# Scores times tokens from high and low fp32r parts, with half of the evacuations on VectorE

**Profiler page.** One profiled execution on the slowest core, in us unless ns is written; L12 is line 12 of the kernel. 1 busy time (PEld: TensorE's weight loads), 2 busy tenths in 40 slices (PEclk: granted clock), 3 DMA queues, 4 the chain that ended last, 5 costly groups with the idle time before them and its releaser, 6 DMA issues.

```text
span 520.2 us, 7000 instructions; the slowest of 8 cores (496.1 to 520.2 us)
## 1 busy us (share of the span) xinstructions
PE 507.1 (97%) x2560; PEld 319.6 (61%) x2560; DVE 264.7 (51%) x500; ACT 217.2 (42%) x374; POOL 80.1 (15%) x53
## 2 busy tenths in 40 slices
PE   6999999999999999999999999999999999999994
PEld 4586566565676666668776565666668883333342
DVE  2864477444665356287544863756853106534322
ACT  3732455322332272468222232767466323442222
POOL 2021121111122111123121121230300000000000
PEclk9888888888888899999999999999999999999999
DMA  8998676676555877545488999999979999999993
GB/s 225 316 340 285 173 211 196 200 214 182 159 170 151 272 217 222 157 139 160 124 249 252 301 329 314 274 330 336 324 210 321 338 298 314 333 335 309 335 336 105
DMA packets 39730, 130.78 MB, mean 251 GB/s; under 512 B 4305, under 2 KB 8657, under 8 KB 39442
## 3 DMA queue, kind: packets, MB, share of 16 engines
q1 hardware_dynamic: 35008, 125.36, 76.5%
q10 hardware_dynamic: 4690, 4.99, 3.6%
HBM read 130.07 MB, written 0.26 MB: 251 GB/s over the span
## 4 chain that ended last, share of the span: by engine, by line
PE 95%; DVE 2%; ACT 1%; issue 1%; POOL 1%; DVEq 0%; POOLq 0%; ACTq 0%
PE bank L699 37%; PE bank L610 37%; PE bank L623 4%; PE bank L707 2%; PE bank L833 2%; PE bank L812 2%; PE bank L823 1%; PE bank L826 1%; PE bank L867 1%; PE bank L850 1%; PE bank L835 1%; PE bank L773 1%; PE bank L764 1%; PE bank L752 1%; PE bank L758 1%; PE bank L677 1%
## 5 line engine op out<-in xcount | busy, mean ns | idle before, releaser
L578 POOL TENSOR_TENSOR w_lo<-raw,w_hi 128x1024 fp32r<-128x1024 f32 x31 | 77.2, 2492 | 287.3 <-ACT w_hi L903 287.3
L610 PE MATMUL bank<-h_hi,w_hi 128*128 128x512 f32 (+1 forms) x264 | 109.9, 416 | 0.0
L610 PE MATMUL bank<-h_lo,w_hi 128*128 128x512 f32 (+1 forms) x264 | 106.0, 402 | 0.0
L610 PE MATMUL bank<-h_hi,w_lo 128*128 128x512 f32 (+1 forms) x264 | 106.0, 401 | 0.0
L969 ACT ACTIVATE btmp<-bank 64x512 f32<-64x512 f32 (+1 forms) x52 | 29.9, 583 | 123.7 <-PE bank L699 123.1
L699 PE MATMUL bank<-raw,own_st 128*64 128x512 f32 (+1 forms) x288 | 80.1, 643 | 0.2 <-DVEq L1457 0.2
L610 PEld LDWEIGHTS bank<-h_hi,w_hi 128*128 128x128 f32 x264 | 53.0, 201 | 26.6 <-issue 15.9
L1287 DVE TENSOR_SCALAR cv<-xpad,cols 128x512 f32<-128x512 f32 x24 | 14.1, 586 | 91.8 <-ACT xpad L936 86.5
L610 PEld LDWEIGHTS bank<-h_hi,w_lo 128*128 128x128 f32 x264 | 53.1, 201 | 10.5
L610 PEld LDWEIGHTS bank<-h_lo,w_hi 128*128 128x128 f32 x264 | 53.2, 201 | 9.9 <-issue 0.6
L1289 DVE SCALAR_TENSOR_TENSOR cv<-xpad,cols,cv 128x512 f32<-128x512 f32 x72 | 56.1, 780 | 2.5
(11 more groups left out here) (264 smaller groups left out, 560.6 us busy)
## 6 DMA issues: line engine op xcount, KB each, us to landing
raw<-in_stream SPq DMA_DIRECT2D x234, 512.0 KB, 9.8
h_tok<-in_x SPq DMA_DIRECT2D x4, 512.0 KB, 8.7
xt<-in_x ACTq DMA_DIRECT2D x4, 512.0 KB, 9.3
memT<-in_memT ACTq DMA_DIRECT2D x1, 1024.0 KB, 10.0
mem<-in_mem ACTq DMA_DIRECT2D x1, 1024.0 KB, 9.4
q_tok<-in_x_own ACTq DMA_DIRECT2D x1, 256.0 KB, 8.0
zg<-in_post ACTq DMA_DIRECT2D x1, 256.0 KB, 9.4
zg<-in_fpost ACTq DMA_DIRECT2D x1, 256.0 KB, 7.9
```

The costliest lines, as they stand in the source:

```text
L578: g.tensor_tensor(w_lo[SLOT[n]][:], raw[SLOT[n]][:], w_hi[ORDER[n] % HI_RING][:].bitcast(F32), ALU.subtract).then_inc(sem("lo_pool"), 1)
L610: last = mm(bank[use % 2][:, c], l[:, w], rr[:, k, c], start=k == 0 and j == 0, stop=k == KT - 1 and j == 2)
```

**Starting point.**

- median of 3 runs: 523.52 us (522.28 to 545.32)
- profiled execution, its own time: 522.28 us
- its span, slowest core (core 4): 520.2 us
- spans of the 8 cores: 496.1, 496.8, 496.2, 498.3, 520.2, 520.1, 496.8, 497.3 us
- granted TensorE clock, mean of a core: 0.941 on cores 4 and 5, 0.995 to 0.997 on the others
- TensorE busy: 507.1 us (97%)
- VectorE, ScalarE, GpSimd busy: 264.7, 217.2, 80.1 us
- weights and inputs moved: 130.78 MB, mean 251 GB/s
- steps X, TensorE busy (L623): 28.9 us, between 387.5 and 423.9 us of the span

**Reference program.**

```python
h = RMSNorm_pre(x)                       # (512, 1024)
q, f_logit, i, og = columns of h @ w_in  # 1024 each
f = lb + (1 - lb) * sigmoid(f_logit); k = 1 - f; g = log(f)
b = cumsum(g) in chunks of 32            # 8 heads of 128
A = tril((q * exp(b - b_ref)) @ (k * exp(b_ref - b)).T)
o = A @ v + (q * exp(b)) @ state         # v = i; state = decayed sum of k v over earlier chunks
o = rmsnorm(o) * gn_w * silu(og)
```

**Modification.** The steps X multiply fp32r parts. New steps "as" (one for each half) make the high part of a half of `AT` on ScalarE (`AT_hi`, a rounding copy) and the low part on VectorE (`AT_lo`, the difference, written in place over AT). New steps "xs" (one for each X) make high and low parts of one column tile of the tokens, in rings of three places of 2 KB each. Each step X is now twelve fp32r products: for each of four token tiles high x high, high x low, low x high. The second half's evacuation moves from ScalarE to VectorE. The silu of og moves from the first half into the second, behind step (X, 1, 1), and the squares and normalization of the first half (hgQ, hgN) stand behind it. The four slab places in which the small parts now live (HI 0, HI 4, ACTS 24, ACTS 28) are free after step (X, 1, 7) instead of after the last tile f.

```diff
--- before.py
+++ after.py
@@ -98,9 +98,11 @@
     ("A", "f", 4), ("T", "ssm", 1), ("own2", 1), ("B", "og", 0), ("hi", "f", 6),
     ("A", "f", 5), ("hi", "f", 7), ("hgA", 2), ("hgL", 2), ("hgB", 2), ("hgE", 2), ("own", 2), ("hgC", 2), ("hgS", 1), ("B", "brssm", 2), ("merge", "brssm", 2), ("xhi", 2), ("xhi", 3),
     ("A", "f", 6), ("own2", 2),
-    ("A", "f", 7), ("hgA", 3), ("hgL", 3), ("hgS", 2), ("B", "og", 1), ("hgB", 3), ("X", 0, 0), ("hgE", 3), ("X", 0, 1), ("X", 0, 2), ("own", 3), ("hgC", 3), ("own2", 3),
-    ("X", 0, 3), ("X", 0, 4), ("ogsilu",), ("X", 0, 5), ("X", 0, 6), ("hgS", 3), ("X", 0, 7), ("B", "vi", 0), ("hgQ", 0), ("hgN", 0),
-    ("X", 1, 0), ("X", 1, 1), ("X", 1, 2), ("X", 1, 3), ("X", 1, 4), ("X", 1, 5), ("X", 1, 6), ("X", 1, 7), ("T", "hg", 0),
+    ("A", "f", 7), ("hgA", 3), ("hgL", 3), ("hgS", 2), ("as", 0), ("xs", 0, 0), ("xs", 0, 1), ("B", "og", 1), ("xs", 0, 2), ("hgB", 3),
+    ("X", 0, 0), ("xs", 0, 3), ("X", 0, 1), ("xs", 0, 4), ("hgE", 3), ("X", 0, 2), ("own", 3), ("xs", 0, 5), ("hgC", 3), ("own2", 3),
+    ("X", 0, 3), ("xs", 0, 6), ("X", 0, 4), ("xs", 0, 7), ("X", 0, 5), ("xs", 1, 0), ("X", 0, 6), ("xs", 1, 1), ("hgS", 3), ("X", 0, 7), ("as", 1), ("xs", 1, 2),
+    ("B", "vi", 0), ("X", 1, 0), ("xs", 1, 3), ("X", 1, 1), ("xs", 1, 4), ("ogsilu",), ("hgQ", 0), ("hgN", 0), ("X", 1, 2), ("xs", 1, 5), ("X", 1, 3), ("xs", 1, 6), ("X", 1, 4), ("xs", 1, 7),
+    ("X", 1, 5), ("X", 1, 6), ("X", 1, 7), ("T", "hg", 0),
     ("B", "vi", 1), ("hgQ", 1), ("hgN", 1), ("B", "brssm", 3), ("B", "brhg", 0), ("T", "hg", 1), ("merge", "brssm", 3),
     ("B", "brhg", 1), ("B", "brhg", 2), ("B", "brhg", 3), ("T", "xo", 0), ("T", "mg", 0), ("T", "mg", 1),
     ("B", "out", 0), ("B", "out", 1), ("T", "mg", 2), ("T", "mg", 3), ("B", "out", 2), ("B", "out", 3), ("B", "out", 4),
@@ -211,13 +213,13 @@
 
 FREED = [(OWN_DONE, None, (("W", 0),)),
          (None, ("sY", GROUPS - 1), (("G", 0), ("G", 4), ("G", 8), ("G", 12), ("AT", 8), ("FX", 0))),
-         (LAST_F, None, tuple(("ACTS", a) for a in (0, 4, 8, 20, 24, 28)) + tuple(("HI", a) for a in (0, 4))),
+         (LAST_F, None, tuple(("ACTS", a) for a in (0, 4, 8, 20))),
          (None, ("hgC", XH - 1), (("KI", 8), ("KI", 12), ("Y", 16))),
          (None, ("X", 0, KT - 1), (("AT", 0),)),
          (None, ("X", 1, 1), (("V", 0),)),
          (None, ("X", 1, 3), (("V", 4),)),
          (None, ("X", 1, 5), (("V", 8),)),
-         (None, ("X", 1, 7), (("V", 12), ("AT", 4))),
+         (None, ("X", 1, 7), (("V", 12), ("AT", 4), ("HI", 0), ("HI", 4), ("ACTS", 24), ("ACTS", 28))),
          (LAST_SLAB["vi", 0], None, (("ACTS", 16),)),
          (LAST_SLAB["vi", 1], None, (("KI", 0), ("KI", 4)))]
 
@@ -374,6 +376,10 @@
         AT = r("AT", [P, 2, TT, GROUPS // 2, OWN])
         r.at += 8 * KB
         Y_AT = (r.at - base) / KB
+        AT_lo = Region(AT_AT, AT_AT + 8)("AT_lo", [P, 2, TT, GROUPS // 2, OWN], F32R)
+        AT_hi = Region(HI, HI + 4)("AT_hi", [P, TT, GROUPS // 2, OWN], F32R)
+        xt_hi = [Region(at, at + 2)(f"xt_hi{i}", [P, TT, P], F32R) for i, at in enumerate((HI + 4, HI + 6, ACTS + 30))]
+        xt_lo = [Region(at, at + 2)(f"xt_lo{i}", [P, TT, P], F32R) for i, at in enumerate((ACTS + 24, ACTS + 26, ACTS + 28))]
         q_tok = r("q_tok", [OWN, D])
         og = r("og", [OWN, D])
         zg = r("zg", [P, INNER])
@@ -614,14 +620,16 @@
             def scores_by_tokens(half, k):
 
                 use = A_USE["X", half, k]
+                u = KT * half + k
                 if k == 0:
-                    pe.wait_ge(sem("ht"), TT)
-                    pe.wait_ge(sem("AT_act"), 2 * half + 2)
-                    pe.wait_ge(sem("AT_dve"), 2 * half + 2)
+                    pe.wait_ge(sem("AT_lo"), half + 1)
+                pe.wait_ge(sem("xt_lo"), u + 1)
                 wait(pe, "a_evac", use - 1)
+                hi, lo = AT_hi, AT_lo[:, half]
                 for t in range(TT):
-                    last = mm(bank[use % 2][:, 0:4 * OWN], xt[:, k, t, :], AT[:, half, t].rearrange("p h t -> p (h t)"),
-                              start=t == 0, stop=t == TT - 1)
+                    for j, (l, rr) in enumerate(((xt_hi, hi), (xt_hi, lo), (xt_lo, hi))):
+                        last = mm(bank[use % 2][:, 0:4 * OWN], l[u % 3][:, t, :], rr[:, t].rearrange("p h t -> p (h t)"),
+                                  start=t == 0 and j == 0, stop=t == TT - 1 and j == 2)
                 last.then_inc(sem("ax"), 1)
 
             ST = {"own": own_st, "xq": xq_st, "xa": xa_st, "h2": h2_st}
@@ -956,7 +964,24 @@
                 act.wait_ge(sem("x_T"), TT)
                 act.dma_start(memT[:], memT_in).then_inc(sem("memT_in"), 16)
 
+            def score_high(half):
+                act.wait_ge(sem("slab_used"), LAST_F + 1)
+                act.wait_ge(sem("AT_act"), 2 * half + 2)
+                act.wait_ge(sem("AT_dve"), 2 * half + 2)
+                wait(act, "ax", KT * half)
+                f(AT_hi[:].rearrange("p t h c -> p (t h c)"), AT[:, half].rearrange("p t h c -> p (t h c)"), ACT.Copy)\
+                    .then_inc(sem("AT_hi"), 1)
+
+            def token_high(half, k):
+                u = KT * half + k
+                act.wait_ge(sem("slab_used"), LAST_F + 1)
+                act.wait_ge(sem("ht"), TT)
+                wait(act, "ax", u - 2)
+                f(xt_hi[u % 3][:], xt[:, k], ACT.Copy).then_inc(sem("xt_hi"), 1)
+
             def scores_by_tokens(half, k):
+                if half:
+                    return
                 act.wait_ge(sem("ax"), KT * half + k + 1)
                 f(sxt[half][:, k].rearrange("p h t -> p (h t)"), bank[A_USE["X", half, k] % 2][:, 0:4 * OWN], ACT.Copy,
                   scale=col("pre", k)).then_inc(sem("a_evac"), 1)
@@ -1241,7 +1266,7 @@
                 down_squares(2)
                 row_rstd(2)
 
-            do = {"hi": high_weights, "uxe": up_residual,
+            do = {"hi": high_weights, "uxe": up_residual, "as": score_high, "xs": token_high,
                   "A": all_tokens, "B": own_tokens, "T": token_to_channel, "norm": norm, "lb": lower_bound, "dtg": dt_log,
                   "ogsilu": og_silu, "hgL": hg_log, "hgE": hg_exp, "dt": dt_softplus, "dtc": dt_decays,
                   "dtL": own_decays, "own": own_exps, "hgS": hg_scores, "xhi": token_scale, "xload": token_load, "memTload": memory_load, "X": scores_by_tokens,
@@ -1577,6 +1602,21 @@
                 ch.settle()
                 dve.sem_inc(sem("own_d"), 1)
 
+            def score_low(half):
+                dve.wait_ge(sem("AT_hi"), half + 1)
+                TTO(AT_lo[:, half], AT[:, half], AT_hi[:].bitcast(F32), ALU.subtract).then_inc(sem("AT_lo"), 1)
+
+            def token_low(half, k):
+                u = KT * half + k
+                dve.wait_ge(sem("xt_hi"), u + 1)
+                TTO(xt_lo[u % 3][:], xt[:, k], xt_hi[u % 3][:].bitcast(F32), ALU.subtract).then_inc(sem("xt_lo"), 1)
+
+            def scores_by_tokens(half, k):
+                if half:
+                    dve.wait_ge(sem("ax"), KT * half + k + 1)
+                    TS(sxt[half][:, k].rearrange("p h t -> p (h t)"), bank[A_USE["X", half, k] % 2][:, 0:4 * OWN],
+                       col("pre", k), None, ALU.mult).then_inc(sem("a_evac"), 1)
+
             def own_tables(i):
                 b = i % 2
                 dve.wait_ge(sem("own_e"), i + 1)
@@ -1752,7 +1792,7 @@
                     STT(o_row[:, c], wo[:, c], row_rs[:, 2:3], x2[:, c], ALU.mult, ALU.add).then_inc(sem("o_ready"), 1)
 
             do = {"A": all_tokens, "B": own_tokens, "T": token_to_channel, "norm": norm, "lb": lower_bound,
-                  "hgA": hg_gate, "hgB": hg_sums, "hgC": hg_keys, "dtT": dt_softplus, "dtd": dt_decay_rates, "dtc": dt_decays,
+                  "as": score_low, "xs": token_low, "X": scores_by_tokens, "hgA": hg_gate, "hgB": hg_sums, "hgC": hg_keys, "dtT": dt_softplus, "dtd": dt_decay_rates, "dtc": dt_decays,
                   "own": own_exponents, "own2": own_tables, "hgS": hg_scores, "hgN": hg_norm, "cconv": c_conv, "segin": seg_inputs,
                   "sT": ssm_tokens, "sY": ssm_output, "qkT": qk_channel, "scores": score_maxima, "pnorm": prob_norm,
                   "pT": prob_tokens, "pm": prob_mem, "ssmn": ssm_norm,
```

**After the run.**

| | before | after |
|---|---|---|
| median of 13 runs | 523.47 us | 534.13 us |
| lowest and highest | 522.28, 545.32 us | 512.41, 536.11 us |
| cores at full clock, median | 497.1 us | 508.9 us |
| core 0, its span in the profiled execution | 496.1 us | 510.1 us |
| TensorE busy, slowest core | 507.1 us | 506.7 us |

The account below looks back on a forecast made before the run. TensorE was taken to bound the kernel around the change (busy 12.81 of 13 us). Terms -5 + 1.5 + 1.5 + 4.5 = +2.5 us, plus 1 us for the weight stream, gave 527 us, range 518 to 533.

Parts of the forecast that it names:

- The late places: Weight stream: four slab places freed at the end of the tokens' product make it fall behind, +1 us.
- The saving of the products: Steps X on TensorE: a unit costs 1.44 us instead of 1.77, so 16 units save about 5 us.
- The late start and the waits of the first half: First parts delay the first unit 1.5 us; scans between low parts in VectorE's list cost another 1 to 2 us.
- The stall at the normalization: Second half: unit (1, 2)'s evacuation stands behind the normalization, which waits for ScalarE; TensorE stalls about 4 to 5 us.
- The strongest other side: Lists overlap better, no normalization stall, enough stream lead, 5 us saved less 1.5 us of start: 520 us; no chance given.

**Why the prediction was wrong: direction right, size a third.**

Forecast were 527 us and a range of 518 to 533 for a kernel that took 523.47 us; the median became 534.13 us. On full-clock cores (those with a mean granted clock above 0.97) the change costs 11.8 us (497.1 to 508.9 us), where +3.5 us had been added up.

**The main cause.** Two costs of about 6 us each, which kernels that repair one or both of them separate. The first is that four places for weight slabs come free only after the last step X instead of after the last tile f. The second is the new order, in which the silu of og, the squares and the normalization stand ahead of evacuations that TensorE needs. The changed kernel takes 508.9 us on full-clock cores. With the four places free early again it takes 502.9 us. With the places late and the silu, the squares and the normalization moved out of the way it takes 502.4 us. With both repairs it takes 496.2 us. So the late places cost 6.2 and 6.0 us, the order 6.7 and 6.5 us, and without either the change is worth -0.9 us against 497.1. (In the two kernels with early places the parts were made in place, with the same number and size of instructions, so the product's values differ.) The late places put into the kernel before, with nothing else, cost 6.7 us.

**The saving of the products: right.** From the first all-token unit of before, 0.12 us per fp32r product of 256 columns had been read, so 1.44 us for twelve against 1.77 us for four plain ones, about 5 us for 16 units. In the trace after, such products start 0.118 us apart at full clock (388.38, 388.50, 388.61 us), 1.41 us a unit, and the plain units start 1.73 us apart (the 1.77 held the end of the last one), so 16 units save 5.1 us. It shows in the time only when nothing else is in the way.

**The late start and the waits of the first half: right.** 1.5 us and 1 to 2 us were forecast. TensorE waited 1.5 us for the low part of the scores and 2.4 us, three times, for low parts of the tokens, where it had waited 0.6 us for evacuations before. With the stall removed, start, waits and saving together leave the stretch with the steps X 0.7 us shorter than before (39.24 against 39.92 us on core 0); the terms give 1.7 us, and 1.0 us stays open.

**The stall at the normalization: right in mechanism, short in size.** An evacuation of the second half was to wait behind the normalization for ScalarE's two table loads, silu and squares, for a stall of 4 to 5 us, put in as 4.5; the terms given for it, 6.7 us of waiting less 2.9 us of work, make only 3.8. The trace has that wait, 5.4 us: a copy of 0.63 us stands ahead of the silu on ScalarE, and the evacuation itself takes another 0.48 us, together 1.1 of the 1.6 us between. What the sum left out is what follows an idle TensorE: from 394 to 400 us of core 0 it was busy 0.60 us, and from 398.8 to 405.6 us the granted clock was 0.50, the lower of its two levels, 1.2 GHz. The same products then start 0.213 us apart instead of 0.118, and the last four units take from 399.48 to 408.07, 8.6 us instead of 4 x 1.41 = 5.6. So on core 0 the stall costs 5.4 + 3.0 us. The terms nearly add up: -5.1 for the products (16 x (1.73 - 1.41)), +1.6 for the start, +1.8 for the waits for low parts (2.4 against 0.6 us of other waits before), +5.4 and +3.0 make +6.7 us; the stretch with the steps X grew from 39.92 to 46.98 us, by 7.1. The Trainium skill, "TensorE: Matmul & The Clock Gate", section "What's actually happening", has the array throttled to 1.2 GHz by default and after idling, and released to 2.4 GHz by activity; the trace agrees, with the two spacings of 0.213 and 0.118 us.

The size of the stall hangs on the copies too. With plain products, no copies and the same new order TensorE waited only 1.0 us and the kernel took 497.7 us on full-clock cores: there the silu starts 0.8 us after the second half's first product, in the changed kernel 3.9 us after it, because copies for later units stand ahead of it in ScalarE's list; and four plain products of 1.73 us a unit cover more of the chain than twelve fast ones of 1.41 us.

**The late places: the step that failed.** One microsecond was added for four slab places that come free after the last step X, and they cost 6 to 7. The argument was that the transfers were busy only 0.78 of the last 40 us. That share is an average: on the slowest core it is full transfers up to about 511 us, hardly 3 us ahead of the last product. Before that there was no free time either: on core 0 the DMA share was 0.97 to 1.03 in every window of 6 us from 376 to 484 us but one (0.90). So the stream has no time to catch up, and the time in which it has no place is lost; of the lead at the very end 1.4 us were free. With the late places alone the stream lost 5.8 us between 376 and 412 us (shares of 0.65 and 0.78 in the first two windows of 6 us, 1.01 and 1.00 before), the steps X took exactly as long, and the part behind them 6.0 us longer, with TensorE waiting for slabs eight times, 3.9 us in all.

**Together.** In the changed kernel the stream lost 16 us: the late places empty it in the first half, and the stall then holds back the very steps that free the next places, so that from 400 to 406 us its share was 0.08. The stream then sets the end: on core 0 its last slab is in at 501.9 us against 486.5 before, 15.4 us later, and the last product ends at 503.4 against 489.4, 14.0 us later. Counted from the same product, the first one of (B, og, 1), the end is later by 7.1 us at the steps X and by 5.7 us behind them, 12.8 us. Core 0 started this stretch 1.3 us later than before, as it already was at 250 us of the trace; the full-clock cores of one execution of the kernel before differ as much there (359.8 to 361.0 us).

**The strongest other side** named was a better overlap without a stall and a stream with lead enough, at 520 us. With both repairs the kernel came to 522.23 us against 522.54, and to 0.9 us less on full-clock cores (medians of its executions 495.8 to 496.7 us, of the kernel before 496.4 to 497.4): the mechanism exists, but needs both repairs, and is worth less than 1%.

**What to carry to other kernels.**

Where transfers run at a share near 1 over the whole last part of a kernel, as here, memory lent to anything else can be paid for in time: four slab places (2.1 MB) held for some 40 us cost 6 to 7 us, about what four slabs take to load (an estimate of 6.3 us, from the 333 GB/s of the kernel before between 411 and 424 us). Look at the share window by window, not at its mean over the tail, and count for how long the stream would have no place.

When an evacuation moves to another engine, read what stands ahead of it in that engine's list and what that waits for. If the wait leaves TensorE idle for some microseconds, add the time at the low clock behind it (3.0 us behind 5.4 us on core 0, none behind 1.0 us); moving three steps gave back 6.5 us at no cost.

**What was not expected of the hardware.**

The price of one and the same stall of 5.4 us differed, because the clock fell at different moments of it. On core 0 of the changed kernel the granted clock was 0.50 from 398.8 to 405.6 us, and the next product started at 399.48, so 6.1 us of products ran at the lower level. With the four places free early it was 0.50 from 396.3 to 403.1 us and the next product started at 399.14, so that only 4.0 us of products did. The stretch with the steps X took 46.98 and 45.86 us. This is no difference of the two kernels: on the six full-clock cores of the changed kernel, each with the same stall, that stretch took 45.8 to 47.1 us. A wait of 1.0 us left the clock at 1.00.
